# Residual x, norm weights and ones of the last stage, loaded in the recurrence's tail into the buffer of z

## The edit

x, the two norm weights and the ones no longer have tiles of their own in the last stage. `OutputInputs` gets their semaphores and two methods: `reside` lays them side by side into z (2080 + 8 + 8 + 128 = 2224 of its 2827 columns), `load_x` issues the four loads. In the last segment of the recurrence SyncE waits for `mixed` and calls `load_x`, between the read of `ain` and the store of `tin`. `output_and_mlp` uses the views and issues the four loads no longer; `common`, the context that holds z, stays open through the last stage.

```diff
--- before.py
+++ after.py
@@ -1777,6 +1777,20 @@
         self.mr, self.ml = (of[:, :].rearrange("p (k t) -> p k t", k=KC) for of in (self.m_raw, self.m_low))
         self.w_in = [s.sem(f"l_w_in{i}") for i in range(EARLY_UNITS)]
         self.mix_in = s.sem("l_mix_in")
+        self.x_in, self.c_in = s.sem("l_x_in"), s.sem("l_c_in")
+
+    def reside(self, of, xT, g2, fg, ones):
+
+        self.x = of[:, 0:KC * NT_OWN].rearrange("p (k t) -> p k t", k=KC)
+        at = KC * NT_OWN
+        self.g, self.f, self.on = of[:, at:at + KC], of[:, at + KC:at + 2 * KC], of[:, at + 2 * KC:at + 2 * KC + P]
+        self.sources = (xT[:, :, PAST:T], g2, fg, ones)
+
+    def load_x(self, sp):
+        x, g, f, on = self.sources
+        sp.dma_start(self.x, x).then_inc(self.x_in, 16)
+        for dst, src in ((self.g, g), (self.f, f), (self.on, on)):
+            sp.dma_start(dst, src).then_inc(self.c_in, 16)
 
     def load(self, sp):
         for u in range(EARLY_UNITS):
@@ -2842,6 +2856,9 @@
                 sp.dma_start(ain[:, :, :], diag_a.rearrange("b u j i -> (b u) j i")).then_inc(a_in, 16)
                 if seg + 2 < NSEG:
                     load_z(seg + 2)
+                if seg == NSEG - 1:
+                    V.wait(sp, "mixed", seg)
+                    late.load_x(sp)
                 for k, (x, made) in enumerate(((tin, ("row", SUB - 2)), (ttr, "inverse"))):
                     G.wait(sp, made, seg)
                     if seg:
@@ -3015,7 +3032,7 @@
     return out
 
 
-def output_and_mlp(nc, outer, xT, late, weights, g2, fg, ones, yT):
+def output_and_mlp(nc, outer, late, weights, yT):
 
 
 
@@ -3032,7 +3049,7 @@
         wh = [s.sb(n_(f"wh{i}"), [P, UNIT_K, P], F32R) for i in range(NH)]
         mr, ml = late.mr, late.ml
         mh = s.sb(n_("mix_high"), [P, KC, N], F32R)
-        x = s.sb(n_("x"), [P, KC, N])
+        x, g, f, on = late.x, late.g, late.f, late.on
         hr, hl = s.twin(n_("h"), n_("h_low"), [P, KC, N])
         hh = s.sb(n_("h_high"), [P, KC, N], F32R)
         ur, ul = s.twin(n_("u"), n_("u_low"), [P, FFB, N])
@@ -3042,13 +3059,10 @@
         rsh = s.sb(n_("rsh"), [P, N])
         rsf = s.sb(n_("rsf"), [P, N])
         yo = s.sb(n_("y"), [P, KC, N])
-        g = s.sb(n_("g2"), [P, KC])
-        f = s.sb(n_("fg"), [P, KC])
-        on = s.sb(n_("ones"), [P, P])
         eps = s.sb(n_("eps"), [P, 1])
         bank = [s.ps(n_(f"bank{i}"), [P, 512]) for i in range(NBK)]
         sbank = [s.ps(n_(f"sum{i}"), [P, 512]) for i in range(2)]
-        c_in, x_in, eps_set = s.sem(n_("c_in")), s.sem(n_("x_in")), s.sem(n_("eps_set"))
+        c_in, x_in, eps_set = late.c_in, late.x_in, s.sem(n_("eps_set"))
         mix_in, w_in = late.mix_in, late.w_in + [s.sem(n_(f"w_in{i}")) for i in range(EARLY_UNITS, NR)]
         w_high, w_low = s.sem(n_("w_high")), s.sem(n_("w_low"))
         m_high, m_low = s.sem(n_("m_high")), s.sem(n_("m_low"))
@@ -3074,9 +3088,6 @@
                     sp.wait_ge(done, u - NR + 1)
                 sp.dma_start(wr[u % NR], weights[u]).then_inc(w_in[u % NR], 16)
 
-            sp.dma_start(x[:, :, :], xT[:, :, PAST:T]).then_inc(x_in, 16)
-            for dst, src in ((g, g2), (f, fg), (on, ones)):
-                sp.dma_start(dst[:, :], src).then_inc(c_in, 16)
             for u in range(EARLY_UNITS, UNITS):
                 load_w(u)
             for k in range(KC):
@@ -3120,7 +3131,7 @@
                 if i == 0:
                     pe.wait_ge(c_in, 48)
                 k = i % KC
-                pe.matmul(sbank[i // KC][:, 0:N], on[:, :], sq[:, i % 2, :], start=(k == 0), stop=(k == KC - 1)).then_inc(summed, 1)
+                pe.matmul(sbank[i // KC][:, 0:N], on, sq[:, i % 2, :], start=(k == 0), stop=(k == KC - 1)).then_inc(summed, 1)
 
             for u in range(UNITS):
                 unit(u)
@@ -3274,13 +3285,13 @@
         project(nc, first, A["x_tile"], A["x_new"], A["x_chunk"], A["x_last"], A["g1"], A["cst_ones"], A["cst_ident"], A["w_fm"], A["w_v"], projT, zseg, lateT, vtok)
         late = OutputInputs(nc, last, outer, A["w_late"], mixT)
         shared = RwkvShared(nc, common, base, cst, wts, zseg)
+        late.reside(shared.z[:, :, 0, :].rearrange("p z t -> p (z t)"), A["xT"], A["g2"], A["fg"], A["cst_ones"])
         early = SampleEarly(nc, common, base, cst, projT, lateT, A["shift0"], A["state0"])
         prompt_attention(nc, first, projT, lateT, vtok, A["mask_w"], A["sinks"], A["cst_ident"], mixT, shared, early, late,
                          [A[x] for x in ("keys_b", "values_b", "unit_a", "cst_mask_b", "cst_mask_a", "sink_a")])
         rwkv_prompt(nc, outer, zseg, lateT, shared, early, late, A["state_p"], A["state_s"], first)
         first.close()
-        common.close()
-        output_and_mlp(nc, outer, A["xT"], late, A["w_late"], A["g2"], A["fg"], A["cst_ones"], A["yT"])
+        output_and_mlp(nc, outer, late, A["w_late"], A["yT"])
 
 
 def kernel(**inputs):
```

## What the kernel has to compute

```python
mix = concat([oa, ob, oc])                  # heads A, B and the recurrence C
x = x + einsum('nlc,cd->nld', mix, w['w_out'])
u = einsum('nld,df->nlf', rmsnorm(x, w['norm2_g']), w['mlp_up'])
x = x + einsum('nlf,fd->nld', square(relu(u)), w['mlp_down'])
y = rmsnorm(x, final_norm_g)
```

## Where the time went without the edit

| | |
|---|---|
| time, median of 3 runs | 1088.26 us (1082.02 to 1111.12) |
| time of the profiled execution | 1087.44 us |
| its span, slowest core (core 7) | 1085.3 us, 27163 instructions |
| spans of the 8 cores | 1063.2 to 1085.3 us |
| PE busy | 908.7 us (84%) |
| DVE busy | 640.5 us (59%) |
| ACT busy | 454.4 us (42%) |
| POOL busy | 362.1 us (33%) |
| DMA | 125.27 MB, mean 115 GB/s |

### One profiled run, no edit

One profiled execution on the slowest core, in us unless ns is written; L12 is line 12 of the kernel. 1 busy time (PEld: TensorE's weight loads), 2 busy tenths in 40 slices (PEclk: granted clock), 3 DMA queues, 4 the chain that ended last, 5 costly groups with the idle time before them and its releaser, 6 DMA issues. The chain is left out here.

```text
span 1085.3 us, 27163 instructions; the slowest of 8 cores (1063.2 to 1085.3 us)
## 1 busy us (share of the span) xinstructions
PE 908.7 (84%) x11465; PEld 833.1 (77%) x11465; DVE 640.5 (59%) x1004; ACT 454.4 (42%) x768; POOL 362.1 (33%) x448
## 2 busy tenths in 40 slices
PE   3888999959999884777568889887868699999996
PEld 3887799859999882435457778776767699999995
DVE  3479577876976213433657666778523566664443
ACT  4656324412523214531466455665411344443431
POOL 2777268656541002101155335534230002220000
PEclk9999999969999996887559799988988899999998
DMA  9262455654568927624021221121112445555552
GB/s 272 90 163 86 142 160 130 132 164 109 106 175 130 166 61 201 199 69 110 7 54 51 52 42 36 52 69 25 22 22 93 103 154 179 177 188 177 176 174 96
DMA packets 100903, 125.27 MB, mean 115 GB/s; under 512 B 54728, under 2 KB 82572, under 8 KB 96944
## 3 DMA queue, kind: packets, MB, share of 16 engines
q1 hardware_dynamic: 100784, 123.55, 43.1%
HBM read 103.36 MB, written 20.16 MB: 114 GB/s over the span
## 5 line engine op out<-in xcount | busy, mean ns | idle before, releaser
L393 PE MATMUL p_bank<-p_hh,p_wh 128*128 128x342 f32 (+1 forms) x500 | 168.7, 337 | 21.6 <-DVE p_stage L789 14.5
L394 PE MATMUL p_bank<-p_hl,p_wh 128*128 128x342 f32 (+1 forms) x500 | 166.4, 333 | 0.0
L393 PEld LDWEIGHTS p_bank<-p_hh,p_wh 128*128 128x128 f32 x500 | 99.2, 198 | 26.7 <-issue 15.1
L3192 DVE TENSOR_TENSOR l_first_w_low<-l_first_w,l_wh 128x1024 fp32r<-128x1024 f32 x54 | 66.5, 1233 | 65.1 <-ACT l_wh L3141 65.1
L394 PEld LDWEIGHTS p_bank<-p_hl,p_wh 128*128 128x128 f32 x500 | 99.6, 199 | 0.0
L395 PE MATMUL p_bank<-p_hh,p_wal 128*128 128x342 f32 (+1 forms) x260 | 87.5, 337 | 0.0
L3141 ACT ACTIVATE l_wh<-l_first_w 128x1024 fp32r<-128x1024 f32 x54 | 57.0, 1056 | 68.5 <-DMA l_first_w<-w_late 62.4
L395 PE MATMUL p_bank<-p_hh,p_wsl 128*128 128x342 f32 x240 | 78.8, 329 | 0.0
L3263 POOL TENSOR_TENSOR l_u<-l_u 128x260 f32<-128x260 f32 x32 | 24.2, 756 | 154.6 <-DVE l_u L3216 154.6
L3112 PE MATMUL l_bank<-l_h_high,l_wh 128*128 128x260 f32 x256 | 73.6, 287 | 0.6 <-DVE l_h_low L3206 0.6
L3112 PE MATMUL l_bank<-l_u_high,l_wh 128*128 128x260 f32 x256 | 73.6, 287 | 0.0
(11 more groups left out here) (428 smaller groups left out, 2601.1 us busy)
## 6 DMA issues: line engine op xcount, KB each, us to landing
l_first_w<-w_late SPq DMA_DIRECT2D x54, 512.0 KB, 3.9
p_war<-w_fm SPq DMA_DIRECT2D x20, 1024.0 KB, 7.7
l_wr<-w_late SPq DMA_DIRECT2D x18, 512.0 KB, 3.8
cp_z<-zseg SPq DMA_DIRECT2D x7, 899.5 KB, 5.4
p_rows<-x_chunk SPq DMA_DIRECT2D x4, 1368.0 KB, 11.2
zseg<-p_stage SPq DMA_DIRECT2D x35, 128.5 KB, 7.0
p_xr<-x_tile SPq DMA_DIRECT2D x8, 512.0 KB, 4.2
out_projT<-p_stage SPq DMA_DIRECT2D x9, 342.0 KB, 9.9
```

Source lines behind the costliest of these rows:

```text
L393: pe.matmul(out, wh_, mh, start=first, stop=False)
L394: pe.matmul(out, wh_, ml, start=False, stop=False)
L3192: dve.tensor_tensor(wl[u % NR], wr[u % NR], wh[u % NH][:, :, :].bitcast(F32), ALU.subtract).then_inc(w_low, 1)
```

## Forecast, written ahead of the run

Core 7 ends last; its last stage waits for the ones before add_x(0), then runs at the pace of VectorE and ScalarE, then of matmuls. 1087.44 - 4.1 (head) + 0.0 (tail) = 1083.3 us, range 1076 to 1091.

## Timing with the edit

The edit saved 0.66% of the run time.

The changed kernel took 1080.89 us in the median of 20 executions against 1087.62 us for the kernel before: a ratio of 0.9934, with a 95% interval of 0.9905 to 0.9963. Ratios and intervals here leave out the executions in which the cores of one die ran at a lower granted clock and the time was longer; the medians and counts include them. Two further comparisons with the kernel before gave 0.9961 (0.9928 to 0.9995) and 0.9945 (0.9912 to 0.9979), so the three together put the gain near (1 - 0.9947) x 1088 = 5.8 us.

What follows compares the result with a forecast made beforehand.

Steps and rivals of the forecast that it cites:

- The head: Start of the last stage up to add_x(0): moving the four loads earlier was to gain 4.1 us; chance 0.60 for 2-5 us.
- What is late next: Last stage after add_x(0) moves earlier: TensorE and weight units 3 and 4 were to be in time, costing nothing.
- ring: Last stage from add_x(0) to the reciprocal: VectorE and ScalarE work in turn, 3.70 us a step against 2.92 of matmuls.
- The slack of 1.5 us claimed for unit 4: Weight unit 4 in the last stage: landing near 859.5 us, wanted at 861.0 us, so 1.5 us to spare.
- The clock as a rival: Last stage, 859.9 to 887.6 us: if TensorE's granted clock set it, gain 5.8 us, time 1081.6 us; chance 0.05.
- One of its signs: Sign that TensorE's clock gives more: a last stage shorter by much more than 4 us on core 7; chance 0.05.
- The neighbours of the transfer: Recurrence's last segment: the ain read ahead of x (nothing to 1.6 us) and the tin store behind; both taken as nothing.
- the sign that the prediction had named: Last segment: GpSimd starting over 3.4 us after ain's issue, or tin's store over about 14 us after it; rival's chance 0.10.
- The fear: Core 4, last segment: 3.2 us of x's transfer left over when the tin store is issued, so up to 3.2 us lost.
- the tail: Recurrence's last segment, where the four issues were added: cost 0.0 us; a rival had x delaying tin's store, chance 0.10.
- segment 5, where z behind `ain` moved nothing: Nearest earlier case: tin store 14.28 us after the ain read with z loads behind, against 14.12 in the last segment without.
- rival of a late-landing slowest core: Last stage: if x lands as late as on core 4 on the core ending last, gain up to 8.7 us; chance 0.08.

Runs made afterwards that it cites:

- Three pieces: Changed kernel with loads back at the last stage's head: small loads, x block 0, weight unit 3, blocks 1-2, blocks 3-7; ratio 0.9981 to before.

## Review

### Why the prediction was right, and where it was off

- **The head.** Forecast: 4.1 us, `add_x(0)` about 8.2 us behind the stage's first operations. Measured: 7.9 to 8.1 us in the means, against 12.8 and 12.9 where the loads stand as before, so 4.8 us over all cores; on core 7 it is 12.21 - 7.79 = 4.4. The two bounds that were left, VectorE free and unit 0's product, are what the row of `add_x(0)` shows.
- **What is late next.** The weights were in time: ring 29.6 us, step 3.71, no stop on a load. The slack of 1.5 us claimed for unit 4 was there: in the three profiles of the change it lands 0.8 to 1.9 us before `high_w(4)`, 1.5 in the mean. Three pieces, with 910 KB of x ahead of it, used it up.
- **The clock as a rival** falls: granted 1.00, and the ring still takes its 29.6 us. One of its signs did show on core 7, a last stage shorter by much more than 4 us: behind the reciprocal it took 193.9 instead of 195.8 us, with a granted clock of 1.00 instead of 0.95 in the first 60.5 us there. But that is not the change: with the loads at the head and the old wait in place this stretch is 193.9 us in the mean, against 194.0 to 194.3 in the change and 194.8 before.
- **The neighbours of the transfer.** The `ain` read and the store were named rightly and paid next to nothing: read to store took 13.5 us in the mean before and 14.1, 13.5 and 13.4 in the three profiles of the change, and from the store to the first read of X0 2.18 us before and 2.27, 1.87 and 2.15 in the change. Two cores of the first profile showed the sign that the prediction had named: on cores 1 and 3 `ain` landed only 4.3 and 4.5 us after its issue, and the store came 15.5 and 15.6 us behind it. In the other two profiles no `ain` took over 3.3 us, so this is not the rule. On core 4, where 3.2 us of transfer were feared left over the earlier trace rows, the store came 13.97 us after the read, against 13.93 before, and the head shrank from 16.77 to 8.22 us: 8.6 us, where the prediction reckoned 8.7. The fear was not put to the test there, though: x took 9.6 us on that core this time.
- **The term that was mis-sized** is the tail, put at 0.0 in the sum "1087.44 - 4.1 + 0.0". The reads of X0, one step behind the store, took (10.26 + 9.85 + 9.53) / 3 = 9.88 us of issue instead of 8.50, the mean of the eight executions without x in the last two segments: 1.4 us. From the `ain` read to the `eps` memset it is 60.85 us in the mean of the three against 59.46 in the eight, 1.4 us again, and (2.6 + 2.4 + 1.9) / 3 = 2.3 long issues a core instead of 1.0, each about 1 us longer than its neighbours, make the same sum. The prediction let "segment 5, where z behind `ain` moved nothing" decide, and looked there at the store alone. Read one row further, the trace of before had a hint: over the cores X0's reads took 8.4 us in the last segment, but 9.1 to 9.7 in segments 1 to 4, each with a load of z, and 10.0 in segment 6, which follows one. Segment 5 was the mildest, 8.7, and segment 0 (7.8) doesn't fit.
- **The slowest core.** The mean gain from the last `ain` read to the end is (296.1 + 295.1) / 2 - (293.1 + 292.4 + 292.2) / 3 = 3.0 us, which is 4.8 at the head less the tail's 1.4, with 0.4 of scatter. The time belongs to one core of eight. With the loads at the head, that stretch spread over 292.4 to 302.0 us in the kernel before, core 4 worst; in the change it spread over 289.9 to 296.3. The maximum fell by (302.0 + 298.7) / 2 - (296.3 + 295.4 + 294.7) / 3 = 4.9 us. But the core with the longest stretch need not end last: before, core 4 ended 5.9 us sooner than core 7. On the cores that did end last the stretch fell by (297.9 + 297.0) / 2 - (296.3 + 294.1 + 291.7) / 3 = 3.4 us, hardly more than the mean. So the prediction's rival of a late-landing slowest core is not borne out, and what lies between 3.4 and the measured 5.8 us stays open; the intervals alone span 0.5 to 10.3 us.

So the wait at the head went as forecast, the tail's 1.4 us were missing from the sum, and that -4.1 us came as near to -5.8 as it did is in part luck: the stretches that the change touches give 3.0 to 3.4 us.

### What to carry to other kernels

Before moving a load to a quieter place, look at what is ahead of its consumer in the same queue: a small load behind a large one is as late as the large one, and cutting the large one into blocks, each issued just behind the load that is needed sooner, did as much as moving it. When a load goes into a stretch that hides it, follow the same engine's next rows as well as the first one, since the price can fall behind the wait that seemed to cover everything. And on many cores look at the core that ends last: it need not be the one that waits longest. Here core 4 waited 9.38 us and core 7, with 4.81, ended last.

### What the chip showed unexpectedly

- While 1040 KB of x were in flight TensorE stood still for 7.66 us within 48 like matmuls (core 7, loads behind the X0 reads). In the changed kernel's first profile such gaps, 3.6 to 8.3 us long by core, begin 4.6 to 7.8 us ahead of the `tin` store, while x is on the way; in the other two they are at most 6.9 us and on some cores under 2. They cost nothing that shows, since TensorE has X0's reads to wait for next.
- x landed 11.6 us after its issue on core 7 before, 14.0 in the change, 17.5 on core 2 with the small loads early, while z's 899.5 KB take 5.4 us. x in eight blocks lands in 4.1 us each. Why one transfer of nearly the same size as z is so much slower was not tried.
- Issues of 4 KB and 64 KB behind x cost SyncE 3.80 and 2.34 us in the change. Why a load of 1040 KB brings more long issues among the X0 reads, even a whole segment after it has landed (9.33 us), is open.
